# Second feed-forward product: sums made two steps ahead, remainders in the other order, and the seven products reordered

### What is the reference?

```python
    h = x + merged @ p['w_out']
    hn = rms_norm(h, p['norm_ff_g'])
    ff = jnp.square(jax.nn.relu(hn @ p['w_ff1'])) @ p['w_ff2']
    return h + ff
```

### Which lines change?

In the second layer, `add_pieces` is called for the step after next, not for the next; the remainder of the inner values is made ahead of that of the weights, in the order in which ScalarE makes the high halves; and in the list of products the second and third change places, and the fifth and sixth. With that order the quarter (0, 0) of the output is complete one product later, so its store moves behind the last load of weights, and the store of (0, 1) waits for the sixth product's second result.

```diff
     PRODUCTS = (
         ((0, 3), ALU.add, False, (0, 3), ALU.add, False, ((0, 0, ALU.add), (1, 1, ALU.add))),
+        ((3,), None, False, (0, 2), ALU.subtract, True, ((0, 0, ALU.add), (1, 0, ALU.add))),
         ((1, 3), ALU.subtract, False, (2, 3), ALU.add, False, ((0, 0, ALU.add),)),
-        ((3,), None, False, (0, 2), ALU.subtract, True, ((0, 0, ALU.add), (1, 0, ALU.add))),
         ((2, 3), ALU.add, False, (0,), None, False, ((1, 0, ALU.add), (1, 1, ALU.subtract))),
+        ((0,), None, False, (1, 3), ALU.subtract, False, ((0, 1, ALU.add), (1, 1, ALU.add))),
         ((0, 1), ALU.add, False, (3,), None, False, ((0, 0, ALU.subtract), (0, 1, ALU.add))),
-        ((0,), None, False, (1, 3), ALU.subtract, False, ((0, 1, ALU.add), (1, 1, ALU.add))),
         ((0, 2), ALU.subtract, True, (0, 1), ALU.add, False, ((1, 1, ALU.add),)))
...
             if n == 5 * self.PAIRS:
                 store_quarter(1, 0, self.adds_until(3))
-            if n == 6 * self.PAIRS:
-                store_quarter(0, 0, self.adds_until(3) + 4)
-        store_quarter(0, 1, self.adds_until(4) + 4)
+        store_quarter(0, 0, self.adds_until(4) + 4)
+        store_quarter(0, 1, self.adds_until(5))
...
             else:
+                self.remainder_t(dve, n)
                 self.remainder_w(dve, n)
-                self.remainder_t(dve, n)
             if n == 3:
                 self.out.mix(dve, 3)
-            if self.FIRST <= n + 1 < self.STEPS:
-                add_pieces(n + 1)
+            if self.FIRST <= n + 2 < self.STEPS:
+                add_pieces(n + 2)
```

### What did one profiled run look like?

One profiled execution on the slowest core, in us unless ns is written; L12 is line 12 of the kernel. 1 busy time (PEld: TensorE's weight loads), 2 busy tenths in 40 slices (PEclk: granted clock), 3 DMA queues, 4 the chain that ended last, 5 costly groups with the idle time before them and its releaser, 6 DMA issues.

```text
span 2292.3 us, 35228 instructions
## 1 busy us (share of the span) xinstructions
PE 2216.3 (97%) x13706; PEld 1996.7 (87%) x13706; DVE 1443.3 (63%) x2196; ACT 1068.5 (47%) x1870; POOL 166.5 (7%) x284
## 2 busy tenths in 40 slices
PE   8999999899998999999899999999999998899998
PEld 6888888788886888888688888999999998899998
DVE  6332455476654666677677554567677686766677
ACT  7533322265664444576634233465555643344432
POOL 0000000211100000000000000011111111111110
PEclk9999999999999999999999999999999999999999
DMA  5334322654546677888764344545546578887886
GB/s 167 108 110 138 119 93 74 164 137 131 146 122 173 227 231 242 254 260 269 248 234 125 89 160 144 175 162 197 205 161 222 168 274 307 260 253 245 271 308 212
DMA packets 227980, 434.92 MB, mean 190 GB/s; under 512 B 16355, under 2 KB 132963, under 8 KB 223116
## 3 DMA queue, kind: packets, MB, share of 16 engines
q1 hardware_dynamic: 188652, 321.71, 43.5%
q0 software_dynamic: 39200, 111.45, 15.6%
HBM read 331.93 MB, written 103.27 MB: 190 GB/s over the span
## 4 chain that ended last, share of the span: by engine, by line
PE 40%; DVE 7%; ACT 3%; issue 0%; DMA 0%; ACTq 0%; DVEq 0%
PE acc L148 11%; PE acc L150 11%; PE acc L149 11%; PE late_acc L148 2%; PE late_acc L149 2%; PE late_acc L150 2%; DVE w_lo L2535 2%; ACT ff_far_t_hi L2462 1%; DVE ff_far_t_lo L2540 1%; ACT w_hi L2465 1%; DVE ff_w_s L2589 1%; DVE ff_part_q L2593 1%; DVE ff_part_v L2593 1%; DVE t_lo L2540 1%; ACT t_hi L2462 1%
## 5 line engine op out<-in xcount | busy, mean ns | idle before, releaser
L148 PE MATMUL acc<-xn_hi,w_hi 128*128 128x512 f32 (+1 forms) x1176 | 420.6, 358 | 23.1 <-DVE xn_lo L617 10.0
L149 PE MATMUL acc<-xn_hi,w_lo 128*128 128x512 f32 (+1 forms) x1176 | 418.1, 356 | 0.0
L150 PE MATMUL acc<-xn_lo,w_hi 128*128 128x512 f32 (+1 forms) x1176 | 417.5, 355 | 0.0
L148 PE MATMUL late_acc<-xn_hi,w_hi 128*128 128x512 f32 (+1 forms) x768 | 285.9, 372 | 3.0 <-DVE late_result_a L867 1.9
L148 PEld LDWEIGHTS acc<-xn_hi,w_hi 128*128 128x128 f32 x1176 | 223.4, 190 | 58.1 <-issue 13.6
L150 PE MATMUL late_acc<-xn_lo,w_hi 128*128 128x512 f32 (+1 forms) x768 | 273.5, 356 | 0.0
L149 PE MATMUL late_acc<-xn_hi,w_lo 128*128 128x512 f32 (+1 forms) x768 | 272.8, 355 | 0.0
L150 PEld LDWEIGHTS acc<-xn_lo,w_hi 128*128 128x128 f32 x1176 | 223.2, 190 | 31.6
L149 PEld LDWEIGHTS acc<-xn_hi,w_lo 128*128 128x128 f32 x1176 | 223.4, 190 | 31.1
L149 PE MATMUL acc<-ff_far_t_hi,w_lo 128*128 128x320 f32 x804 | 249.7, 311 | 0.0
L148 PE MATMUL acc<-ff_far_t_hi,w_hi 128*128 128x320 f32 x540 | 168.4, 312 | 12.4 <-ACT hn_plain L2490 8.2
(11 more groups left out here) (312 smaller groups left out, 4609.4 us busy)
## 6 DMA issues: line engine op xcount, KB each, us to landing
w_raw<-in_w_tiles SPq DMA_DIRECT2D x82, 512.0 KB, 4.2
ff_w_s<-in_w_ff SPq DMA_DIRECT2D x64, 512.0 KB, 5.2
gates<-s_t_ops POOLq DMA_DIRECT2D x86, 320.0 KB, 3.6
ff_part_q<-s_u_T POOLq DMA_DIRECT2D x34, 640.0 KB, 5.9
c_w<-s_ac SPq DMA_DIRECT2D x20, 1024.0 KB, 5.0
ff_part_v<-s_u_T POOLq DMA_DIRECT2D x31, 640.0 KB, 5.5
s_late_T<-late_result_s SPq DMA_DIRECT2D x20, 640.0 KB, 7.1
ff_w_a<-in_w_ff SPq DMA_DIRECT2D x12, 1024.0 KB, 5.9
```

The lines of the kernel that those rows point to most:

```text
L148: pe.matmul(out, w_hi, x_hi, start=first, stop=False, skip_group_check=onto)
L149: pe.matmul(out, w_lo, x_hi, start=False, stop=False, skip_group_check=onto)
L150: return pe.matmul(out, w_hi, x_lo, start=False, stop=last, skip_group_check=onto)
```

### How fast was the old version?

| | us |
|---|---|
| time, median of 3 runs (lowest to highest) | 2295.55 (2292.86 to 2296.75) |
| the profiled execution, its own time | 2294.14 |
| its span in the trace | 2292.3 |
| PE (TensorE) busy | 2216.3 (97%) |
| DVE (VectorE) busy | 1443.3 (63%) |
| ACT (ScalarE) busy | 1068.5 (47%) |
| POOL (GpSimd) busy | 166.5 (7%) |
| mean granted TensorE clock | 0.991 |

### Did it help?

Faster: a run takes 1.1% less time than it did.

| | before | after |
|---|---|---|
| time, median of four runs (lowest to highest), us | 2294.66 (2292.86 to 2296.75) | 2269.34 (2268.52 to 2271.72) |
| ratio, 95% interval | | 0.9892 [0.9881, 0.9904] |
| span in the trace, us | 2292.3 | 2266.8 |

The account below looks back on a forecast made before the run. TensorE bounds the span, but a 4.16 us VectorE-ScalarE loop exceeds its 3.51 us step in products with sums on both sides. Of 24.5 us lost, 4.5 us were left: 2295.5 - 20 = 2275.5 us, range 2269 to 2287.

Parts of the forecast that it names:

- What bounds: TensorE over the span; in second-layer products with sums on both sides, a 4.16 us VectorE-ScalarE loop; 24.5 us lost.
- The edit that does it: Second layer: sums two steps ahead open the loop, VectorE needing 2.77 us a step, 3.5 with an add; most of 24.5 us back.
- The reserve: 4.5 us of the 24.5 us left unrecovered, for the first product, where DMA is 93% busy, and the later stores.
- The loads: Products with sums on both sides need 336 GB/s; late loads could hold up VectorE: 2300 us, slower at 0.05.
- The new order: A lighter product between the first two heavy ones speaks against loads holding up VectorE; no size given.
- The ceiling that the prediction took for DMA: DMA limit set near 325 / 0.93 = 349 GB/s, against 336 GB/s needed by products with sums on both sides.

### Why was the prediction right?

The cause of the gain is the loop between VectorE and ScalarE. In the three products of the second layer with sums on both sides, a step took 4.16 us before, since ScalarE began the high halves only when VectorE had finished the sum, and VectorE then idled 1.39 us for them; TensorE needs 3.51 us. Three runs that shorten the loop in different ways, and the whole change, all bring about the same: the sums two steps ahead alone 2269.61 us, the remainder of the inner values first alone 2270.81, both 2268.45, the whole change 2269.34, against 2294.66 to 2295.16 for the kernel before on the chips of these runs. One run changed nothing of the loop but moved the copies at which TensorE was seen waiting: 2294.76 us.

Point by point:

- What bounds. The prediction took the period of 4.16 us and TensorE's pace from the trace and set 24.5 us as what was lost in three stretches. That is about what came back: 25.3 us by the medians, of which these stretches give 24.5 - 0.7 = 23.8 us in the traces; the rest is less than the 3 us by which executions of one kernel differ. The start of the first product is part of it: TensorE's stop there, for VectorE's reading of the first layer's last result, fell from 2.9 to 0.6 us.
- The edit that does it. The prediction gave the gain to the sums two steps ahead. They are enough (2269.61 us alone), but they were not needed: the other order of the two remainders, to which the prediction gave no share, does nearly as much alone (2270.81 us).
- The reserve. The one term that was mis-sized is the 4.5 us left for the first product's loads and for the later stores, and it makes up most of the 6 us by which the forecast, 2275.5 us, was too high. The measured 2269.34 us lies only 0.3 us above the lower end of the range, 2269 to 2287, so the range held only just. In 1856 to 1923 us, the first product, 0.7 us were lost. The stores cost nothing that shows: from 2258 us to the end of the span the last matmuls and what follows them took 2266.8 - 2258 = 8.8 us, for 29 matmul records, and before, from 2283 us, 2292.3 - 2283 = 9.3 us for as many.
- The loads. They were named as the way to a slower kernel. In the trace of before VectorE waited for no load in the second layer; after the change loads did hold it up, twice, in the first product. Its timeline after the change:

```profile
1894.17 0.69 DVE L2588 TENSOR_TENSOR ff_w_s<-ff_w_s 128x512 f32<-128x512 f32 x1 [0.94 <-DMA ff_w_s<-in_w_ff]
1900.06 0.83 DVE L2592 TENSOR_TENSOR ff_part_v<-ff_part_v 128x640 f32<-128x640 f32 x1 [5.20 <-DMA ff_part_v<-s_u_T]
```

  VectorE was far enough ahead that TensorE went on through these 6.1 us without a stop. The lead is what the open loop gives: a step takes VectorE 3.42 us with an add, against TensorE's 3.51, and 2.68 us without one in the first product.
- The new order. The prediction counted it as a help against the loads. VectorE's waits for loads were shorter with it, 6.1 us, than without it, 14 us with the other two edits and 9 us with the sums two steps ahead alone (one trace each); it gains nothing on top, for none of them reached TensorE. By itself, with the loop as it was, the order gained 7 us (2287.88 us): TensorE's stops for copies are shorter, 8.2 us for 14.0, and none of them is left at the start of the last product.

What the prediction did not see is how the loss was paid. In a product with sums on both sides VectorE and ScalarE fall behind by 4.16 - 3.51 = 0.65 us a step, 10.4 us in 16 steps. With a ring of five buffers TensorE can be up to four steps, 14 us, behind its inputs, and such a lead could cover one such product. But the lead is asked back when the product ends: ScalarE's program has the copy of the finished product behind the high halves of three steps of the next one, and the next product may not start in those banks until they are copied. So at the starts of the second, the third and the last product TensorE stood until ScalarE had made those three steps: 7.15, 5.74 and 1.08 us. The stops name ScalarE's copy as the releaser, and the copy is not the cause: put two steps earlier, it left the time at 2294.76 us, with 30 waits of 0.4 us in place of three stops, and TensorE's steps at those waits took 4.15 us, the length of the loop.

The lower clock after the long stops does not look like a cost of its own either. With the copies two steps earlier the granted clock was 1.00 through 1923 to 2050 us, where it had been 0.95, and the time was the same (2294.76 us). A likely reason, which no run shows by itself: while TensorE ran at 0.25 us a matmul, the loop ran on and filled the ring.

The Trainium skill, "Perfetto Trace Analysis", Optimization Strategies, advises: "When the matmul engine is idle waiting for other engines to finish their work, optimize those engines that are blocking the critical path to keep the matmul engine going." The traces agree, with the stress on the path: the engine that ended the waits, ScalarE at its copies, was not what held the path up: moving the copies gained nothing (2294.76 us), and changing the order of VectorE's work gained 24 to 26 us.

### What carries over to other kernels?

Where two engines feed a third in turn, add up one full turn (here sum, high halves, remainders: 4.16 us, with 1.39 us of idle time in it) and set it against the third engine's step; busy shares (VectorE 63%, ScalarE 47%) hide such a loop. Either take an operation out of the turn by changing the order on one engine (0.53 us here, nearly enough alone) or work one step further ahead; both at once brought no more than one. A long wait at a stage's end may be a debt run up all through the stage: move the thing waited for, and if the total stays, as it did here (24.3 us lost for 24.5), the debt is elsewhere.

### What did the runs show of the hardware?

The ceiling that the prediction took for DMA, 325 GB/s over a share of 0.93 = 349 GB/s, was low. In 1856 to 1923 us the changed kernel moved 360 GB/s at a share of 0.99, loads and stores together, 364 by the same sum. The Trainium skill, "DMA: Bandwidth & Descriptors", Specifications, gives about 358 GB/s as the HBM limit of one core, half of what two cores share; this kernel runs on one core, and the trace lies a little above that figure in this stretch.
